# The decay exponent of an SSD mixer: one product of 15 rows per chunk, fed by small DMAs

## The edit

The sums of a unit are loaded, chunk by chunk, into partitions 32s to 32s+14 of two operands: `SEGA` holds 12 rows of sums (3 parts x 4 heads) and 3 rows of ones, `SEGM` holds 12 constant rows of minus one or zero per head, and 3 rows with the sums of the four heads side by side. One product of 15 rows then adds both sums. The 96 rows go through DRAM (`A3S`), stored once per tile, and eight small DMAs per unit bring the parts back. For group 0, chunk 0 moves from the end of step u to early in the next step, on TensorE and on ScalarE. `A3` has one buffer in place of two.

```diff
         def seg(v, s):
-            t, g = UNITS[v]
-            A3 = A3t[t.i % 2]
             p = bank(4, (ACTd, ("l", v, s)))
             if v == 0 and s == 0:
                 pe.wait_ge(*DVEd.at("setupB"))
-            if g == 0 and s == 0:
-                pe.wait_ge(*PLd.at("a3", t.i))
             pe.matmul(p[:, :], IDB[:, :], bc(NEGB.unsqueeze(1), [128, 4, 128]), start=True, stop=False, skip_group_check=True)
-            pe.matmul(p[:, :], A3[0:96, s * 128:(s + 1) * 128], bc(INDB[0:96, 32 + 4 * g:36 + 4 * g].unsqueeze(2), [96, 4, 128]), start=False, stop=False, skip_group_check=True)
-            for h in range(4):
-                ins = pe.matmul(p[:, h * 128:(h + 1) * 128], bc(INDB[0:96, 4 * g + h:4 * g + h + 1], [96, 128]), A3[0:96, s * 128:(s + 1) * 128],
-                                start=False, stop=h == 3, skip_group_check=True)
-            ins.then_inc(*PEd.up(("seg", v, s)))
+            if s == 0:
+                pe.wait_ge(*SGd[v % 2].at(v))
+            r = slice(32 * s, 32 * s + 15)
+            pe.matmul(p[:, :], SEGA[v % 2][r, :], SEGM[v % 2][r, :], start=False, stop=True, skip_group_check=True).then_inc(*PEd.up(("seg", v, s)))
...
                 if wp:
                     yprod(w, 3)
+                if vp and UNITS[v][1] == 0:
+                    seg(v, 0)
                 if vp:
                     btr(v)
...
-                if up:
+                if up and g:
                     seg(u, 0)
...
                 if v is not None:
                     silu(v, 3)
+                if vp and UNITS[v][1] == 0:
+                    lexp(v, 0)
                 if wp:
                     sq_y(w, 0)
                     sq_y(w, 1)
...
-                if up:
+                if up and g:
                     lexp(u, 0)
...
+        def a3_store(t):
+            q.wait_ge(*PLd.at("a3", t.i))
+            q.dma_start(out=A3S[t.i % 2], in_=A3[0:96, :]).then_inc(*A3d.up((t.i,)))
+            q.wait_ge(*A3d.at(t.i))
+
+        def seg_load(v):
+            t, g = UNITS[v]
+            if v == 0:
+                q.wait_ge(*DVEd.at("setupB"))
+            if v >= 2:
+                q.wait_ge(*PEd.at("seg", v - 2, 3))
+            parts = A3S[t.i % 2].rearrange("(r g h) t -> r g h t", r=3, h=4)[:, g]
+            for s in range(4):
+                c = slice(s * 128, (s + 1) * 128)
+                q.dma_start(out=SEGA[v % 2][32 * s:32 * s + 12, :], in_=parts[:, :, c]).then_inc(*SGd[v % 2].up())
+                q.dma_start(out=SEGM[v % 2][32 * s + 12:32 * s + 15, :].rearrange("r (h t) -> r h t", h=4), in_=parts[:, :, c]).then_inc(
+                    *(SGd[v % 2].up((v,)) if s == 3 else SGd[v % 2].up()))
...
                 if vp:
                     dg_load(v)
+                if up and gg:
+                    seg_load(u)
                 if i:
                     u_load(4 * i + 3)
...
                 if i in OL:
                     next_row(*OL[i])
+                if up and gg == 0:
+                    a3_store(t)
+                    seg_load(u)
```

More of the change, by code:

```diff
@@ L15 @@
 EPS = 1e-6
-C_ID, C_PTRI, C_PSA, C_PNEG, C_STRI, C_SSA, C_SNEG, C_SSEL, C_MASKB, C_END = (
-    0, 128, 256, 384, 896, 960, 1024, 1280, 1296, 1360)
-C_IND, C_S_END = 1296, 1296
+C_ID, C_PTRI, C_PSA, C_PNEG, C_STRI, C_SSA, C_SNEG, C_SSEL, C_SEG, C_END = (
+    0, 128, 256, 384, 896, 960, 1024, 1280, 1296, 1808)
+C_S_END = 1296
 PF_RGCW, PF_RGCB, PF_BA, PF_BX, PF_LAM, PF_SCW, PF_SCB, PF_SNW, PF_D, PF_END = 0, 32, 40, 48, 56, 64, 192, 224, 240, 256
@@ L116, in build @@
     CDSCR = dscr("cdscr", [32, 64], F32)
+    A3S = dscr("a3s", [2, 96, 512], BF16)
     def sb(name, shape, dt=F32):
@@ L202, in build @@
     VV = a.get([128, 4, 32])
+    SEGM = [a.get([128, 512], BF16) for _ in range(2)]
     a = Arena(GUB)
@@ L212, in build @@
     TRI = a.get([128, 128]); SAM = a.get([128, 128]); ONE = a.get([128, 128])
-    IND = S1[:, 0:64]; NEGB = a.get([128, 128], BF16); INDB = a.get([128, 64], BF16)
+    NEGB = a.get([128, 128], BF16); a.get([128, 64], BF16)
     WDT = a.get([128, 256], BF16)
@@ L230, in build @@
     DDt = [e[:, :, 32:64] for e in EEt]
-    A3t = [a.get([128, 512], BF16) for _ in range(2)]
+    A3 = a.get([128, 512], BF16)
+    SEGA = [a.get([128, 128], BF16) for _ in range(2)]; a.get([128, 256], BF16)
     DTA3 = a.get([128, 4, 96])
@@ L358, in build @@
     XBd = Progress(nc, "xb_full", table, 16)
+    A3d = Progress(nc, "cumulative_stored", table, 16)
+    SGd = [Progress(nc, "seg_full%d" % j, table, 16) for j in range(2)]
     XBOd = Progress(nc, "xb_stored", table, 16)
@@ L1190, in ee @@
             a.wait_ge(*PEd.at("a3", t.i))
-            a.activation(out=A3t[t.i % 2][0:96, :], in_=where("a3", t.i)[0:96, :], func=AF.Copy).then_inc(*ACTd.up(("a3", t.i)))
+            if t.i:
+                a.wait_ge(*A3d.at(t.i - 1))
+            a.activation(out=A3[0:96, :], in_=where("a3", t.i)[0:96, :], func=AF.Copy).then_inc(*ACTd.up(("a3", t.i)))
         def merge_gate(t, dc, n):
@@ L1608, in dt_sums @@
                 v.wait_ge(*PLd.at("mt", t.i - 2, 7))
-            v.tensor_tensor(out=S1[0:96, :], in0=where("a3", t.i)[0:96, :], in1=A3t[t.i % 2][0:96, :], op=ALU.subtract).then_inc(*DVEd.up(("took", "a3", t.i)))
+            v.tensor_tensor(out=S1[0:96, :], in0=where("a3", t.i)[0:96, :], in1=A3[0:96, :], op=ALU.subtract).then_inc(*DVEd.up(("took", "a3", t.i)))
             v.wait_ge(*DVEd.now())
@@ L1838, in vector_program @@
         v.tensor_scalar(out=HPF[:, 16:24], in0=NSP8, scalar1=0.5, scalar2=None, op0=ALU.mult).then_inc(*DVEd.up())
-        v.tensor_copy(INDB, IND).then_inc(*DVEd.up())
+        v.wait_ge(*PEd.at("gu", 0, 3))
+        for j in range(2):
+            v.tensor_copy(SEGM[j], S2).then_inc(*DVEd.up())
+            v.memset(SEGA[j], 1.0).then_inc(*DVEd.up())
         v.tensor_scalar(out=NEGB, in0=TRI, scalar1=-1.0, scalar2=30000.0, op0=ALU.add, op1=ALU.mult).then_inc(*DVEd.up())
@@ L2308, in mixer_first @@
             xn_load(PT[0])
-            for c0, n, buf in ((C_PTRI, 128, TRI), (C_PSA, 128, SAM), (C_IND, 64, IND)):
+            for c0, n, buf in ((C_PTRI, 128, TRI), (C_PSA, 128, SAM), (C_SEG, 512, S2)):
                 q.dma_start(out=buf, in_=consts_d[:, c0:c0 + n]).then_inc(*CST2d.up())
@@ L2545, in _consts @@
     c[0:64, C_SSEL:C_SSEL + 16] = (sq[:, None] == np.arange(16)[None, :])
-    r = np.arange(96)
-    c[0:96, C_IND:C_IND + 32] = (r[:, None] % 32 == np.arange(32)[None, :])
-    c[0:96, C_IND + 32:C_IND + 64] = -(c[0:96, C_IND:C_IND + 32])
+    r = k % 32
+    c[:, C_SEG:C_SEG + 512] = -((r[:, None] < 12) & (r[:, None] % 4 == np.arange(512)[None, :] // 128)).astype(np.float32)
     return c
```

## The computation

```python
acs = jnp.cumsum(dt * A.reshape(G, R), axis=2)
seg = acs[:, :, :, None] - acs[:, :, None, :]
mask = jnp.tril(jnp.ones((q, q), bool))[:, :, None, None]
lmat = jnp.exp(jnp.where(mask, seg, -jnp.inf))
cb = jnp.einsum('bcign,bcjgn->bcijg', C, B)
w = cb[..., None] * lmat * dt[:, :, None]
y_diag = jnp.einsum('bcijgr,bcjgrp->bcigrp', w, x)
```

## The kernel as it stood

| what | value |
|---|---|
| time, median of 3 runs | 2710.79 us (2707.93 to 2713.83) |
| profiled execution: its time, its span | 2711.97 us, 2710.9 us |
| spans of the 8 cores | 2686.1 to 2710.9 us |
| TensorE busy over the span | 2271.2 us (84%) |
| VectorE, ScalarE, GpSimd busy | 1417.8, 1287.4, 851.8 us |
| in 944 to 1232 us (Mixer), of 288 us: TensorE, VectorE, ScalarE busy | 258.19, 235.83, 211.60 us |
| chain of waits that ended last: TensorE, VectorE, issue, DMA, ScalarE | 48%, 16%, 11%, 10%, 9% |

### Profiler output for the unedited kernel

The page is one execution under the profiler, slowest core; times in us unless marked ns, Lnnn a source line. Parts: engine busy times, 40 slices in busy tenths (PEclk is TensorE's granted clock), DMA queues, the critical chain, the costliest instruction groups (busy, mean ns, idle before and its releaser), DMA issues.

```text
span 2710.9 us, 49119 instructions; the slowest of 8 cores (2686.1 to 2710.9 us)
## 1 busy us (share of the span) xinstructions
PE 2271.2 (84%) x14522; PEld 1206.8 (45%) x14522; DVE 1417.8 (52%) x2255; ACT 1287.4 (47%) x2378; POOL 851.8 (31%) x1493
## 2 busy tenths in 40 slices
PE   5889895995777799988998789977757779999898
PEld 3334342442444455544554445543335544444444
DVE  1132313224887887777878878773446522322212
ACT  2132322123777777766777677765543322221211
POOL 5221212022755554543554344442222210010100
PEclk9999997997988899988999999988875589999999
DMA  9995654478997466555335353246449892121201
GB/s 181 171 142 83 109 71 82 63 135 125 158 137 152 98 136 134 123 137 174 98 120 156 119 168 106 88 148 220 187 165 272 267 308 102 55 78 32 90 1 55
DMA packets 278048, 355.61 MB, mean 131 GB/s; under 512 B 124678, under 2 KB 220942, under 8 KB 271212
## 3 DMA queue, kind: packets, MB, share of 16 engines
q1 hardware_dynamic: 121132, 287.90, 32.5%
q0 software_dynamic: 156656, 64.56, 23.1%
HBM read 365.66 MB, written 98.04 MB: 171 GB/s over the span
## 4 chain that ended last, share of the span: by engine, by line
PE 48%; DVE 16%; issue 11%; DMA 10%; ACT 9%; POOL 4%; SPq 1%; DVEq 1%; ACTq 0%; another core or an unknown queue 0%; POOLq 0%
PE bank L484 10%; PE bank L487 9%; PE bank L514 5%; PE bank L534 4%; DVE arena L1501 4%; PE bank L709 2%; DVE arena L1548 2%; PE bank L681 2%; DMA arena<-wd 2%; DMA arena<-mscr 2%; PE bank L691 2%; PE bank L699 1%; PE bank L550 1%; DMA arena<-xp 1%; ACT arena L1167 1%
## 5 line engine op out<-in xcount | busy, mean ns | idle before, releaser
L1501 DVE SCALAR_TENSOR_TENSOR arena<-arena 128x512 f32<-128x512 f32 (+1 forms) x600 | 451.1, 752 | 94.4 <-ACT arena L1067 26.5
L534 PE MATMUL bank<-arena 128*128 128x512 bf16 (+1 forms) x1920 | 413.1, 365 | 58.4 <-DMA arena<-dtw 19.0
L1472 DVE TENSOR_TENSOR arena<-arena,bank 128x512 bf16<-128x512 f32 x176 | 120.9, 687 | 521.1 <-PE bank L487 502.4
L484 PE MATMUL bank<-arena 128*128 128x512 bf16 x1408 | 343.6, 388 | 37.9 <-DVE arena L1440 9.4
L1005 ACT ACTIVATE arena<-bank 128x512 f32<-128x512 f32 x176 | 104.5, 596 | 488.7 <-PE bank L484 488.7
L487 PE MATMUL bank<-arena 128*128 128x512 bf16 x1408 | 335.1, 381 | 0.0
L514 PE MATMUL bank<-arena 128*128 128x512 bf16 (+1 forms) x1320 | 292.6, 381 | 0.6 <-DVE arena L1440 0.6
L534 PEld LDWEIGHTS bank<-arena 128*128 128x128 bf16 x1920 | 166.4, 103 | 240.0 <-issue 105.7
L484 PEld LDWEIGHTS bank<-arena 128*128 128x128 bf16 x1408 | 136.1, 99 | 201.4 <-issue 53.5
L487 PEld LDWEIGHTS bank<-arena 128*128 128x128 bf16 x1408 | 138.7, 99 | 169.6 <-issue 6.2
L1868 POOL TENSOR_SCALAR rs<-ss 128x1 f32<-128x1 f32 (+2 forms) x134 | 28.1, 209 | 570.4 <-ACT arena L938 391.1
(11 more groups left out here) (251 smaller groups left out, 4033.4 us busy)
## 6 DMA issues: line engine op xcount, KB each, us to landing
arena<-uscr SPq DMA_DIRECT2D x160, 512.0 KB, 6.5
arena<-mscr SPq DMA_DIRECT2D x40, 1280.0 KB, 8.9
arena<-x SPq DMA_DIRECT2D x46, 512.0 KB, 4.6
x<-arena SPq DMA_DIRECT2D x32, 512.0 KB, 5.8
arena<-sss SPq DMA_DIRECT2D x16, 1024.0 KB, 9.2
o_sss<-arena SPq DMA_DIRECT2D x16, 1024.0 KB, 6.2
arena<-xp SPq DMA_DIRECT2D x30, 512.0 KB, 5.0
uscr<-win POOLq DMA_DIRECT2D x48, 256.0 KB, 6.9
```

The source lines that it names most:

```text
L484: ins = pe.matmul(pg[:, :], F["WG"][j][:, k, o:o + 128], F["XNT"][:, k, :], start=k == 0, stop=k == 7)
L534: ins = pe.matmul(p[:, 0:t.T], slot[:, k * 256 + off:k * 256 + off + 128], X[:, k, 0:t.T], start=k == 0, stop=k == 7)
L1472: v.tensor_tensor(out=F["HT"][:, fc, :], in0=F["SG"][fc % 2], in1=BANK[2 * (fc % 2) + 1][:, :], op=ALU.mult).then_inc(*DVEd.up(("ht", ph, ...
L1501: v.scalar_tensor_tensor(out=xc[:, 0:T_], in0=wk[:, kk * sh:kk * sh + T_], scalar=PF[:, base + kk:base + kk + 1], in1=xc[:, 0:T_], op0=ALU ...
```

## Timing with the edit

Run time went up by 2.1%.

The changed kernel takes 2764.76 us (median of 4 runs, 2761.15 to 2773.01) against 2709.36 us before; the ratio is 1.0214 (95% interval 1.0193 to 1.0235). It is 55 us slower. In some executions the four cores of one half of the chip run slower, whatever the kernel: ratios use the undisturbed executions alone, and where a trace has such a half, the rows are from a core of the other.

The account below looks back on a forecast made before the run. The prediction took the Mixer's tensor, vector and scalar engines to take turns, TensorE fuller but none of TensorE and VectorE saturated. Sum: 2711 - 25 + 36 = 2722 us, leaned lower to 2719 us, range 2692 to 2742.

Parts of the forecast that it names:

- the late loads: In the Mixer, group 0's sums were to be ready near 1231.7, wanted at 1220.98; transposes some 13 us late per tile.
- The removed products: Four short 128-column products per chunk in the Mixer, 0.40 us x 128 chunks = 51 us of TensorE, counted as 25 us saved.
- priced like the 96-row one: The new 15-row product in the Mixer was to cost the same as the 96-row product, as both stream 512 columns.
- Half of TensorE's time was to count: TensorE often waits for VectorE behind the dropped Mixer products, so 25 us of the 51 us was counted as gain.
- the 36 us of the prediction for four tiles: Cost of group 0's late sums in the Mixer: 9 us counted per tile, over four tiles.
- later waits for VectorE absorb a few: Of some 13 us delay per tile in the Mixer, later VectorE waits take up a few us, leaving 9 us.
- the loads of groups 1 to 7 are hidden: Small DMAs for these groups, issued most of a step ahead in the Mixer, should be hidden; no cost was counted.
- my leaning lower: Forecast set at 2719 us, below the 2722 us sum, since the first tile has no row store ahead of it.

## Looking back

### Why the prediction was wrong in size

The prediction was 2719 us with a range of 2692 to 2742; the direction (slower, chance 0.55) was right, and for a right reason, the late loads, but 2765 us lies outside.

The main cause of the outcome is that the sums of group 0 reach their buffers late, once per tile: TensorE stands 13.7, 3.8, 12.3 and 12.3 us in tiles 0 to 3, 42 us in all, ScalarE stands with it, and TensorE comes back at the slow clock (granted clock 0.50 in 1250 to 1252, behind the wait in tile 2). In tiles 2 and 3 they are late because the store of the sums stands behind the previous tile's row store and load. With the store and loads of these sums issued ahead of the row store, the two waits of 12.3 us vanished and the kernel gained 22 us (ratio 1.0134 in place of 1.0214). The waits of the other two tiles, 13.5 us net of the 4.0 us that stood there before, were read from the trace and not taken away by a run. The second cause is the new place of group 0's first chunk: the old kernel with this move alone was 14 us slower (1.0052). The old kernel with the store and loads alone, into buffers that no product reads, was 5 us slower (1.0020, interval 0.9998 to 1.0042). Together: 22 + 13.5 + 14 + 5 = 54.5 us, against 55 measured. That the two agree so closely is in part luck: the pieces were measured in different kernels, each to some us, and that they add up is not shown. The single buffer of `A3` was not tried alone.

Point by point:

- The removed products, priced as "51 us of TensorE, half of it counts, 25 us": the step that failed first. I read 0.40 us a chunk from busy time, where every product is shown with its pipelined tail. By starts, the four short products took 0.22 us at full clock. And the 15-row product is not priced like the 96-row one: its weights are not loaded ahead, nor are those of the 128-row product after it, so mask and sums take 0.63 us where the old chunk took 0.66. With all 128 rows in that product, the pair took 0.43 us. Some 4 us of TensorE were saved, of which a third, about 1 us, can have reached the end.
- Half of TensorE's time was to count: too much. The old kernel without its 96-row product of 512 columns, 28 us of TensorE, was 9 us faster (0.9967), about a third.
- The late loads of group 0, behind the row store in SyncE's queue: the mechanism was right for tiles 2 and 3. The pieces were mis-sized: 4.6 us in place of 3 for the store (1.8 to 3.4 us once it was issued ahead of the row store and load), 0.73 and 0.43 us per issue in place of 0.32, and 1.2 us in place of 2.5 for the last load to land, so the transposes came 17 us later behind the carried product than before, where I had 13. The chain was not equal in all tiles: I left out the row store for the first tile alone, but it stands in tiles 2 and 3 alone. In tile 1 TensorE waited 3.8 us. In tile 0 it waited 13.7 us with no row store ahead: 7.65 us of that came after the last load was issued, while the DMA engines were full with copies of weights (busy share 1.33 to 1.43). So the 36 us of the prediction for four tiles stand near the 22 + 13.5 us found for them, but as a total that is luck.
- Of 13 us a tile I let later waits for VectorE absorb a few and counted 9: two waits of 12.3 us cost 22 us, 11 each, so little was absorbed. TensorE's wait for VectorE later in the step stays at 3.97 us with and without the stall.
- The new place of the chunk was not a term of its own. I had seen that ScalarE waits there, but not that the place costs without any load to wait for: with the move alone the transposes waited 3.7 us in tile 2, where it was 0.5, and ScalarE made two more table loads per tile, 14 us in all.
- That the loads of groups 1 to 7 are hidden held: TensorE waited for the sums four times, once a tile, for group 0 only, and the store and loads alone cost 5 us, an interval that includes none.

The sum of the prediction with the measured terms is about 1 us of gain and 54.5 us of cost. Of the miss of 46 us, 24 us are the gain that was not there, 14 us the moved chunk, 5 us the DMAs (not told apart from none), and 3 us my leaning lower.

### What to carry to other kernels

Price a matmul by the distance between starts, not by its busy time, and look at whether the weight load of the next one is still hidden when its row count changes. A value that goes through DRAM on its way to an in-order engine needs its whole chain (what is ahead in the queue, store, receipt, issue of every load) set against the moment it is wanted; here a late start of 12.3 us per tile cost about 11 us at the end, the stretch at the slow clock behind it included. A function moved on ScalarE between two passes of another table brings its own wait and two table loads with it, here 14 us over four tiles.

### What the runs showed of the hardware

- A switch between a 128-row and a 15-row product costs about 0.09 us each way: 0.31 and 0.32 us from start to start, against 0.22 us with 128 rows in both.
- Eight tiny loads (3 KB each) take 4.9 us from the first issue to the end of the last (1243.75 to 1248.65): 0.73 us for the 12-row part and 0.43 us for the 3-row part, where the issue of a 512 KB row load is shown with 0.32 us.
- A store of 96 KB to DRAM, from its issue to that of the first load that waits for it: 4.0 to 6.9 us right behind a load of 512 KB (tiles 2 and 3 of the changed kernel, eight cores), 1.8 to 3.4 us without one in the 9 us before it (the same tiles with the order changed).
- The last of eight such loads was followed by the product that waits for it after 1.2 us in a quiet stretch, and after 7.65 us where the DMA engines were full (busy share 1.33 to 1.43).
- A wait of 12.3 us ran at a granted clock of 0.50, which had fallen behind a gap of 2.15 us just ahead of it. A gap of 3.70 us, in the kernel with the moved chunk alone, was followed by eight products in 3.62 us in place of 1.89.
